# The gate blocks beside mixer B's attention as rounded-fp32 passes on split operands

**Trace summary.** How to read it: one execution, slowest core, us unless ns; L and a number is a source line. 1 busy time by engine, 2 the same in 40 slices (tenths; PEclk the granted TensorE clock), 3 DMA queues, 4 the chain that set the end, 5 groups by cost and what they waited for, 6 DMA issues and landing times. The chain is left out here.

```text
span 1356.3 us, 15327 instructions
## 1 busy us (share of the span) xinstructions
PE 1187.9 (88%) x5415; PEld 662.1 (49%) x5418; DVE 575.5 (42%) x1277; ACT 464.4 (34%) x1107; POOL 302.6 (22%) x310
## 2 busy tenths in 40 slices
PE   6889999989997999887489799999899989998772
PEld 5754554557783343322167444445577734333220
DVE  5436763348553222211354467533494622222113
ACT  5123553352231333322242235433532313333220
POOL 5622000017410222111144120000373112222110
PEclk9999999999997999999889999999999979999996
DMA  7331310230547999999632113103306479999995
GB/s 263 88 84 31 125 62 1 63 123 22 217 167 308 419 419 419 420 420 418 247 147 82 43 32 125 63 0 63 125 20 261 191 309 419 419 419 420 419 404 212
DMA packets 72570, 287.81 MB, mean 212 GB/s; under 512 B 15915, under 2 KB 21122, under 8 KB 46880
## 3 DMA queue, kind: packets, MB, share of 16 engines
q1 hardware_dynamic: 59322, 263.16, 50.0%
q0 software_dynamic: 9728, 16.81, 3.3%
q10 hardware_dynamic: 3430, 6.71, 1.4%
HBM read 278.76 MB, written 24.64 MB: 224 GB/s over the span
## 5 line engine op out<-in xcount | busy, mean ns | idle before, releaser
L1265 PE MATMUL bank<-expert_gate_up,xeT 128*64 128x512 f32 x1024 | 238.7, 609 | 32.7 <-DMA expert_gate_up<-w_exp_up_dram 31.2
L981 PE MATMUL bank<-hT,ring 128*128 128x512 f32 x512 | 253.4, 603 | 2.4 <-ACT gate_tanh L610 1.6
L1747 DVE TENSOR_TENSOR gu<-bank,gu_half 64x512 f32<-64x512 f32 x64 | 43.7, 683 | 329.9 <-ACT gu_half L788 329.9
L1265 PEld LDWEIGHTS bank<-expert_gate_up,xeT 128*64 128x64 f32 x1024 | 77.5, 140 | 186.0 <-issue 133.7
L1850 POOL DMA_INDIRECT y_rows<-y_expert,idx_scatter x64 | 63.8, 998 | 363.8 <-ACT y_expert L808 321.3
L1288 PE MATMUL bank<-expert_down,heT 128*64 128x512 f32 x512 | 124.0, 603 | 20.4 <-issue 20.4
L981 PEld LDWEIGHTS bank<-hT,ring 128*128 128x128 f32 x512 | 83.8, 191 | 64.2 <-issue 58.7
L788 ACT ACTIVATE gu_half<-bank 64x512 f32<-64x512 f32 x64 | 38.0, 594 | 224.3 <-PE bank L1265 224.3
L1824 POOL TENSOR_TENSOR w_oab_lo<-ring,w_oab_hi 128x512 fp32r<-128x512 f32 x32 | 46.1, 1462 | 303.1 <-ACT w_oab_hi L703 303.1
L1540 DVE TENSOR_REDUCE unit_stats<-bank 128x1 f32<-128x128 f32 (+3 forms) x64 | 31.5, 492 | 125.1 <-PE bank L1040 125.1
L674 ACT ACTIVATE probs<-bank,unit_stats 128x128 f32<-128x128 f32 (+3 forms) x64 | 33.8, 528 | 102.2 <-DVE unit_stats L1541 102.2
(11 more groups left out here) (199 smaller groups left out, 1971.2 us busy)
## 6 DMA issues: line engine op xcount, KB each, us to landing
expert_gate_up<-w_exp_gate_dram SPq DMA_DIRECT2D x64, 1024.0 KB, 22.7
expert_gate_up<-w_exp_up_dram SPq DMA_DIRECT2D x64, 1024.0 KB, 26.1
expert_down<-w_exp_down_dram SPq DMA_DIRECT2D x64, 1024.0 KB, 27.6
ring<-w_in_dram SPq DMA_DIRECT2D x10, 2048.0 KB, 10.6
ring<-w_o_dram SPq DMA_DIRECT2D x4, 2048.0 KB, 11.1
y_loaded<-y_rows SPq DMA_DIRECT2D x8, 1024.0 KB, 8.0
ring<-w_in_dram SPq DMA_DIRECT2D x4, 1024.0 KB, 9.9
ring<-w_ob_dram SPq DMA_DIRECT2D x2, 2048.0 KB, 7.6
```

Of the source, the lines that this page charges most:

```text
L981: ins = pe.matmul(b[:, :], w[:, k, col:col + P], hT[:, k, :], start=k == 0, stop=k == KD - 1)
L1265: ins = pe.matmul(bank[2 + e % 2][n * SLOTS:(n + 1) * SLOTS, :], xeT[:, e // 2 % 2, n * 4 + c, e % 2 * SLOTS:(e % 2 + 1) * SLOTS], w[:, n ...
L1747: dve.tensor_tensor(r[0:SLOTS, :], bank[2 + e % 2][0:SLOTS, :], gtmp[0:SLOTS, e % 2, :], ALU.add).then_inc(gsm, 1)
```

**Old kernel.**

| | before |
|---|---|
| median of 3 runs | 1359.59 us |
| profiled execution, its own time | 1358.1 us |
| its span | 1356.3 us |
| TensorE matmuls busy over the span | 1187.9 us (88%) |
| VectorE, ScalarE, GpSimd busy over the span | 575.5, 464.4, 302.6 us |
| gate matmuls (L981), both layers | 253.4 us busy, 512 records |
| their idle before | 2.4 us |
| granted TensorE clock, mean | 0.962 |

**Task.**

```python
def mixer_block(x, ...):
    h = rmsnorm(x, attn_norm)
    proj = h @ w_in                       # 1024 x (512+128+128+256+128+32+2048)
    qa, ka, va, cq, ckv, kpe, glog = split(proj)
    ya = sliding_window_attention(qa, ka, va, a_sinks, rel_table) @ w_oa   # mixer A
    qb, kb, vb = ...                      # from rmsnorm(cq) @ w_qb, rmsnorm(ckv) @ w_kvb, kpe
    yb = causal_block_attention(qb, kb, vb) @ w_ob                         # mixer B, 8 heads
    gates = sigmoid(glog + b_gate)        # 2048 columns: 16 blocks of 128
    ga, gb = gates[..., :1024], gates[..., 1024:]
    return (ga * ya + gb * yb) @ w_o

for l in range(2):
    x = x + mixer_block(x, ...)
    x = x + hier_moe(rmsnorm(x, ffn_norm[l]), ...)    # 32 experts, top 1 group, top 2 in it
```

**Modification.** The gate blocks 8 to 15 of each layer (those computed beside mixer B's scores) are no longer fp32 matmuls. The transposed input is kept in its rounded part and rest: the rest moves to a place where it survives, the rounded part is copied by ScalarE during the projections into the place of the residual rows X. The weights of a block are rounded by ScalarE (two blocks ahead) and their rest is taken by GpSimd. Each of the 8 matmuls of a block becomes three rounded-fp32 passes. In these steps the gate matmuls of a step are issued in one piece at its end and no longer in three portions. The residual rows lie in DRAM meanwhile: layer 0 reads the input again, layer 1 stores its rows first; they are loaded back when the last gate block is done. The small bias table moves as well, so that ScalarE waits for its store ahead of mixer B's rows.

```diff
@@ -142,6 +142,7 @@
           w_gate, w_up, w_down, consts, hot, out):
     h_dram = nc.dram_tensor("h_rows", (T, D), F32).ap()
     y_dram = nc.dram_tensor("y_rows", (4 * T, D // 2), F32).ap()
+    x_dram = nc.dram_tensor("x_kept", (TT, P, D), F32).ap()
     bias_dram = nc.dram_tensor("bias_rows", (AH, P, BIAS_W), F32).ap()
 
     with ExitStack() as ctx:
@@ -173,7 +174,11 @@
 
 
         hT_hi = at("hT_hi", [P, KD, T], F32R, 64 * K)
-        hT_lo = at("hT_lo", [P, KD, T], F32R, 80 * K)
+        hT_lo = at("hT_lo", [P, KD, T], F32R, 204 * K)
+        hT_kept = at("hT_hi_kept", [P, KD, T], F32R, 96 * K)
+        gw_first = at("gate_w_hi_first", [P, 2, KD, P], F32R, 136 * K)
+        gw_ring = at("gate_w_hi", [P, 4, KD, P], F32R, 112 * K)
+        gw_lo = [at(f"gate_w_lo{c_}", [P, KD, 512], F32R, 16 * s_ * K) for c_, s_ in ((2, 3), (3, 2))]
         c_hi = [at("c0_hi", [P, KD, 512], F32R, 32 * K), at("c1_hi", [P, KD, 512], F32R, 48 * K)]
         c_lo = [at("c0_lo", [P, KD, 512], F32R, 16 * K), at("c1_lo", [P, KD, 512], F32R, 0)]
         CAT = [1, 0]
@@ -245,9 +250,9 @@
         gffn = at("gain_ffn", [P, D], F32, 144 * K)
         unit = at("unit_stats", [P, 48, 8], F32, 186 * K)
         rt = at("routing", [P, 512], F32, 186 * K)
-        pre_rel = at("rel_rows", [BUCKETS + 1, AH], F32, 204 * K)
-        pre_hot = at("hot_rows", [BUCKETS + 1, BIAS_W], F32, 205 * K)
-        pre_bias = at("bias_sb", [AH, BIAS_W], F32, 207 * K)
+        pre_rel = at("rel_rows", [BUCKETS + 1, AH], F32, 144 * K)
+        pre_hot = at("hot_rows", [BUCKETS + 1, BIAS_W], F32, 145 * K)
+        pre_bias = at("bias_sb", [AH, BIAS_W], F32, 147 * K)
         assert misc <= 204 * K and base + 221 * K <= nc.sbuf_usable_end, (misc, nc.sbuf_usable_end - base)
 
         GU_AT, DN_AT = (0, 48, 32, 16, 80, 112), (204, 212, 64, 158, 188, 136)
...
@@ -347,6 +353,7 @@
         MLA_JOBS = TT
         STEPS = NU + 4
         JOBS = 2 * KD
+        SPLIT_FROM = 8
         GATE_MM = JOBS * KD
         GATES_END = STEPS - 5
         UNIT_MM = GATE_MM - MLA_JOBS * KD
@@ -359,6 +366,14 @@
             z_ = c_ % 2
             b_ = bank[7] if q < MLA_JOBS else bank[6 + q % 2]
             return (2, 0, 3, 2)[c_], j_ * P, gate_t[c_ // 2][:, j_, z_, :], 4 * (c_ // 2) + j_, z_, b_
+
+        def gate_high(q):
+            n = q - SPLIT_FROM
+            return gw_first[:, n, :, :] if n < 2 else gw_ring[:, (n - 2) % 4, :, :]
+
+        def gate_raw(q):
+            slot_, col = gate_job(q)[0:2]
+            return slot(slot_).rearrange("p (k n) -> p k n", k=KD)[:, :, col:col + P]
 
         def col_rows(l):
             return ((colrows[0:8, :], attn_norm[l].rearrange("(k p) -> k p", p=P)),
@@ -425,6 +440,10 @@
                         for dst, src in pairs:
                             sp.dma_start(dst, src).then_inc(w_in_dma[name], 16)
 
+                    if l > 0:
+                        for tt in range(TT):
+                            sp.wait_ge(comb, TT * (l - 1) + tt + 1)
+                            sp.dma_start(x_dram[tt], X[:, tt, :]).then_inc(x_kept, 16)
                     sp.wait_ge(pj, TT)
                     load("g0", (k_view(2, 512), w_in_cols(l, C_GATE, 512)))
                     if l == 0:
@@ -445,6 +464,9 @@
                     wo_v = w_o[l].rearrange("(k p) n -> p k n", p=P)
                     load("wo0", (k_view(4, 512), wo_v[:, :, 0:512]))
                     load("wo1", (k_view(5, 512), wo_v[:, :, 512:1024]))
+                    sp.wait_ge(gates_ps, JOBS)
+                    for tt in range(TT):
+                        sp.dma_start(X[:, tt, :], x_dram[tt] if l else x[0, tt * P:(tt + 1) * P, :]).then_inc(x_back, 16)
 
                     sp.wait_ge(mg, 1)
                     sp.dma_start(wr[:, :, 0:GROUPS], w_rg[l].rearrange("(k p) n -> p k n", p=P)).then_inc(late_ld, 16)
@@ -583,6 +605,10 @@
                         act.wait_ge(pj, i + 1)
                         if i >= 2:
                             act.wait_ge(pj_ss, i - 1)
+                        if i == TT and l > 0:
+                            act.wait_ge(x_kept, 16 * TT * l)
+                        if i >= TT:
+                            act.activation(hT_kept[:, i - TT, :], hT_hi[:, i - TT, :].bitcast(F32), ACT.Copy).then_inc(hT_cp, 1)
                         if i == 0:
                             act.wait_ge(c_ld[2], 16 * (l + 1))
                         if i < TT:
@@ -611,7 +637,17 @@
                                        scale=0.5).then_inc(ge, 1)
 
 
+                    def gate_hi(q):
+
+                        c, j = divmod(q, 4)
+                        if j == 0:
+                            act.wait_ge(w_in_dma[("g0", "g2", "g1", "g3")[c]], 16)
+                        act.wait_ge(gates_ps, q - 3 if q >= SPLIT_FROM + 6 else q - 1)
+                        act.activation(gate_high(q), gate_raw(q), ACT.Copy).then_inc(gw_h, 1)
+
                     def mla_T(tt):
+                        if tt == 0:
+                            act.wait_ge(hT_cp, KD)
                         for b in range(4):
                             act.wait_ge(p2_tp, 4 * tt + b + 1)
                             act.activation(qkT[0:QK, 4 * b:4 * b + 4, tt * P:(tt + 1) * P],
@@ -641,6 +677,7 @@
                             act.wait_ge(p2_ss, tt)
                         act.activation(sq2[:, :, :], qk[:, tt % 2, :, :], ACT.Square).then_inc(p2_sq, 1)
 
+                    act.wait_ge(bias_st, 16)
                     mla_rows(0)
                     mla_rows(1)
                     gate_tanh(0)
@@ -649,7 +686,6 @@
                     gate_tanh(1)
                     mla_T(1)
                     mla_rows(3)
-                    act.wait_ge(bias_st, 16)
                     act.dma_start(bias[:, :, :], bass.AP(bias_dram.tensor, P - 1, [[BIAS_W - 1, P], [P * BIAS_W, AH], [1, 2 * P]]))\
                         .then_inc(bias_ld, 16)
                     gate_tanh(2)
@@ -725,6 +761,8 @@
                             probsT(s - 2)
                         while s >= 1 and done < GATE_JOBS_DONE[min(s, STEPS) - 1]:
                             gate_tanh(done)
+                            if SPLIT_FROM <= done + 2 < JOBS:
+                                gate_hi(done + 2)
                             done += 1
                         if s in (NU - 6, NU - 3):
                             wab_split(0 if s == NU - 6 else 1)
@@ -967,7 +1005,7 @@
                     def gate_matmul(i):
                         q, k = divmod(i, KD)
                         slot_, col, _, _, _, b = gate_job(q)
-                        if q % 4 == 0 and k == 0:
+                        if q in (0, 4) and k == 0:
                             pe.wait_ge(w_in_dma[("g0", "g2", "g1", "g3")[q // 4]], 16)
                         if k == 0:
 
@@ -977,6 +1015,17 @@
                                 pe.wait_ge(ge, q - 1)
                             elif q > 0:
                                 pe.wait_ge(ge, q)
+                        if q >= SPLIT_FROM:
+                            if k == 0:
+                                pe.wait_ge(hT_cp, KD)
+                                pe.wait_ge(gw_l, q - SPLIT_FROM + 1)
+                            hi, lo = gate_high(q)[:, k, :], gw_lo[q // 4 - 2][:, k, col:col + P]
+                            pe.matmul(b[:, :], hi, hT_kept[:, k, :], start=k == 0, stop=False)
+                            pe.matmul(b[:, :], hi, hT_lo[:, k, :], start=False, stop=False)
+                            ins = pe.matmul(b[:, :], lo, hT_kept[:, k, :], start=False, stop=k == KD - 1)
+                            if k == KD - 1:
+                                ins.then_inc(gates_ps, 1)
+                            return
                         w = slot(slot_).rearrange("p (k n) -> p k n", k=KD)
                         ins = pe.matmul(b[:, :], w[:, k, col:col + P], hT[:, k, :],
                                         start=k == 0, stop=k == KD - 1)
@@ -1097,6 +1146,7 @@
 
                     done = MLA_JOBS * KD
                     for s in range(STEPS):
+                        parts = 3 if GATE_DONE[s] <= SPLIT_FROM * KD else 1
                         for part in range(3):
                             if part == 0 and s < 16 and s % 2 == 0:
                                 scores_A(s)
@@ -1109,7 +1159,7 @@
 
                             before = GATE_DONE[s - 1] if s else 0
                             until = before + -(-(GATE_DONE[s] - before) * (part + 1) // 3)
-                            while done < until:
+                            while done < until and (parts == 3 or part == 2):
                                 gate_matmul(done)
                                 done += 1
 
@@ -1595,6 +1645,8 @@
                                                  ALU.subtract).then_inc(mg, 1)
                     def xmix(i):
                         nh, tt = divmod(i, TT)
+                        if i == 0:
+                            dve.wait_ge(x_back, 16 * TT)
```

(11 more changed lines are left out.)

**Outcome.** Change in run time: -1.7%.

The changed kernel takes 1335.8 us (median of 4 runs, 1333.87 to 1337.71) beside 1359.76 us for the kernel before: 24.0 us less, ratio 0.9832 with a 95% interval of 0.9812 to 0.9852. The profiled execution took 1337.71 us, with a span of 1335.8 us beside 1356.3 us before, so the two traces differ by 20.5 us. The other 3.5 us lie between executions of one kernel: the profiled one of the changed kernel was the slowest of its four (two took 1333.9 us), that of the kernel before was at the fast end of its own. The traces do not show what these 3.5 us are.

A forecast was written before the change was run, and what follows sets the result against it. TensorE was taken to set the pace in mixer B's steps, busy 87.26 of 88.00 us. The sum was 1359.6 - 23 (gate price) - 3 (one piece) + 3 (copies) + 1 (short waits) = about 1338 us, range 1331 to 1349 us.

The forecast's parts named there:

- The price of the passes: Gate matmuls in mixer B's steps: 0.68 instead of 0.86 us each, 11.5 us a layer, 23 us in all saved.
- One piece per step: Mixer B's steps: one switch between kinds of work spared in some 31 steps of each layer, 1 to 2 us a layer.
- The copies during the projections: ScalarE's copies of eight input tiles delay its part of each projection tile; TensorE waits 1 to 2 us a layer.
- Short waits on the softmax: Mixer B's steps, shortened to about 2.6 us, leave softmax about 1.2 us to spare; waits of 0 to 2 us a layer.
- The strongest way to the other side: Mixer B: slowed VectorE or too little softmax time; TensorE waits over 0.5 us in 62 steps, 31 us back, about 1368 us.
- the first mechanism: GpSimd's subtractions slow VectorE, one of two ways given for TensorE's waits before mixer B's transposes, 31 us in all.
- The waits for the residual rows: Return of the rows, 2 MB, after the gate work: some 50 us to land, with no cost entered in the sum.
- its two added costs: TensorE's waits from ScalarE's copies in the projections, 1 to 2 us a layer, and on mixer B's softmax, 0 to 2.

**Why the prediction was right, and which terms were off.**

**The main cause.** In the steps of mixer B TensorE sets the pace, and three rounded passes cost it less than one fp32 matmul: 0.68 against 0.86 us from start to start in a long run, and 0.164 us less among the other work of these steps. With only the passes turned back into fp32 matmuls, and everything else of the change kept, the kernel took 1360.12 us beside 1356.85 us for the kernel before on the same chip: the whole gain was gone. The stretch of mixer B's steps, from its first scores to the first output product, grew from 94.7 to 106.65 us a layer; 105.1 us is what it takes with the same fp32 matmuls and no side work, so 10.4 us of it are the passes and 1.5 us are subtractions of GpSimd that held VectorE longer there. With one of the three passes left out the kernel took 1304.63 us, 14.5 us a layer less in these steps, which is 64 times the 0.227 us from one pass to the next. So these steps follow TensorE's passes one to one, in both directions. The Trainium skill, page "FP8 and Floating Point Precision", section "TensorE Precision Notes", has a true fp32 matmul as four passes through the array; the trace agrees roughly, since 0.86 us is 3.8 times 0.228 us.

**The price of the passes** was forecast at 0.18 us less for each of 128 matmuls, 23 us. From the begin of the first causal-mask matmul of mixer B to that of the last, layer 0 took 98.62 us before and 88.13 us with the passes in three portions as before: 10.5 us a layer, 21 us, or 0.164 us a matmul. With the gate matmuls in one piece on both sides it is 105.1 beside 94.7 us, 10.4 us a layer. So this term was about 2 us too large. It was read from long runs of one kind, and among other work the passes save a little less. Which neighbour takes the difference is not shown: the first pass of a group costs 0.32 us instead of 0.23, but one group fewer per step saved 1.4 us a layer with passes and 1.5 us with fp32 matmuls, so the number of groups is not it.

**One piece per step** was forecast at 1 to 2 us a layer. Put back to three portions the stretch grew by 1.4 us a layer, and the one piece alone on the kernel before shortened it by 1.5 us. That bears the term out. The whole times moved further than these 3 us, by 5 us or more in both comparisons (1340.9 beside 1335.8 us, 1351.77 beside 1356.85 us), and the part outside this stretch is not explained beyond pieces at another granted clock.

**The copies during the projections** were forecast to cost 1 to 2 us a layer. TensorE's wait there went from 0.4 to 1.5 us over both layers, about 0.5 us a layer: over-sized, as the copy of 0.63 us starts in time in which ScalarE was idle, and only the last ones reach the end of the chain.

**Short waits on the softmax** were forecast at 0 to 2 us a layer, with a slack of 1.2 us per unit and steps of about 2.6 us. The mean step was 2.80 us, down from 3.18, and no waits were added: 1.8 us in 4 waits before and after, and 1.9 us even with a pass fewer. A normalisation that was held 1.85 us longer than usual did not make TensorE wait either. The slack was under-sized.

**The strongest way to the other side** held that GpSimd's subtractions slow VectorE, or that the softmax gets too little time, so that TensorE waits in every step, for 31 us in all. It fell as a sum, but the first mechanism is real, and in two places. Once a layer it costs time where the prediction had not looked: the subtraction for the first rounded block falls in mixer A's last steps, one VectorE operation with two inputs from SBUF lasted 1.25 instead of 0.16 us, until the subtraction ended, TensorE waited 0.77 us, and these steps grew by 1.0 us in each layer. This cost was missing from the forecast. Twice a layer it holds a normalisation in mixer B (2.14 and 0.69 instead of 0.29 us) and costs nothing there. That depends on where the subtractions fall: with fp32 matmuls in place of the passes seven normalisations a layer were held, and the stretch took 1.5 us more than without the side work. Cut into four, the subtraction held no operation for longer than one part. The Trainium skill, page "SBUF — State Buffer", section "SBUF: two separate sides", says that a GpSimd operation and a VectorE operation in a mode that uses two ports, or with two SBUF inputs where the GpSimd operation reads SBUF, take one port pair by an exclusive lock, for the whole instruction. The trace agrees for two inputs, the ends being 190.64 and 190.63 us; the mode of the normalisation is shown by no run here, though it ended at 223.00 us and the subtraction at 222.91.

**Nothing was given back later.** The first output product came 10.2 us earlier in layer 0 (289.5 instead of 299.7 us) and the last expert product 9.9 us earlier; in layer 1 it was 20.4 and 20.2. The waits for the residual rows did not appear. In layer 1 their loads were issued from 945.1 to 949.8 us and landed within 14.0 us; VectorE reached the wait for them at 1007.8.

Added up for both layers: 21.0 for the passes and 2.8 for the one piece, less 2.0 in mixer A's last steps and 1.1 in the projections, makes 20.7 us, beside 20.5 us between the two traces. So close a match is partly luck, as pieces at a lower clock move single stages by over 1 us from run to run.

The forecast added up to 22 us. Against these terms its gain was 2.2 us too high, its two added costs were 4 us where 1.1 us appeared, and 2.0 us were left out, so that the errors nearly cancelled. The measured gain of 24.0 us between the medians is 3.3 us more than the terms explain. The median of 1335.8 us lies inside the range of 1331 to 1349 us and 2 us from the forecast of 1338 us. The main mechanism held; that the number came so close is in part luck.

**What to carry to other kernels.**

Where TensorE is busy throughout at the full clock, price a change of matmul kind by the distance between starts, not by the durations of records, and read it among the same mix of work: 0.18 us a matmul in a long run was 0.164 us in the mix, and one group of gate work fewer per step was worth about 0.05 us with either kind. Side work on idle engines cost about 3 us here, but 8.4 us beside fp32 matmuls, of which the rows show 5. Most of what they show is a long GpSimd instruction on SBUF that holds a short VectorE operation until it ends, and whether that costs time depends on the slack at that moment. Look for such pairs in every stage in which the new work runs and where it begins, and do not count on cutting it to pieces, since each operation of the chain can be held anew. A run with one pass fewer tells in one go what slack the other engines still have.

**What was not expected of the hardware.**

Cut in four, a GpSimd subtraction of 2.35 us took 2.79 us and held three VectorE operations instead of one. Not only VectorE operations with two tiles as input were held: a normalisation with one tile and one value per partition lasted up to 2.60 us instead of 0.49 (with the passes turned back into fp32 matmuls). The output products of layer 1, 460 records, took 100.8 us at a granted clock of 1.00 and 102.4 us at 0.98, so that two kernels can differ by 1.6 us in a stage in which TensorE does the same.
